# Expert tail, last scatter, second norm and router of a decoder layer, reordered by halves

### Which function is being tuned?

```python
# 256 tokens, D_MODEL 1024, 64 experts of width 256, 8 chosen per token, one shared expert
x = layer_norm(DEEPNORM_ALPHA * x + mix, ln1_g, ln1_b)
scores = sigmoid(x @ w_router)
choice = scores + router_bias
group_score = sum(top_k(choice.reshape(N, 8, 8), 2)[0], axis=-1)   # the 4 best of 8 groups stay
eidx = top_k(where(emask, choice, -inf), 8)[1]
wts = take_along_axis(scores, eidx)
wts = wts / sum(wts) * 2.5
acc[tok] += swiglu(x[tok], w_gate_e[e], w_up_e[e], w_down_e[e]) * wt   # for every expert e
out = acc + swiglu(x, w_gate_s, w_up_s, w_down_s)
x = layer_norm(DEEPNORM_ALPHA * x + out, ln2_g, ln2_b)
```

### Which lines change?

Six edits. (1) `down_done` counts each half of a down result. (2) The four last pairs stand outside the loop, and the last two gather nothing and form no `pick` or `wpick` for a batch that does not exist. (3) The last scatter goes column half by column half. (4) In the second norm, ScalarE scales the first tile and GpSimd adds its bias; VectorE ends the second tile by halves, and the output leaves by halves. (5) In the first norm the second tile is ended by halves, the router's matmuls wait by halves, and the low parts of x1 are written in four pieces, two of them behind later steps. (6) The last eight matmuls of the shared expert's gate (four chunks of 128, two each in the trace) come behind those of the positions, and `most`, the largest count of an expert, is formed ahead of the weights.

```diff
 # TensorE
         for t in range(TT):
-            pe.wait_ge(ln_vec, LN_TILE * (t + 1))
             for m in range(2):
+                pe.wait_ge(ln_vec, LN_TILE if t == 0 else LN_ALL - 1 + m)
...
-            pe.wait_ge(x1T_act, 2 + t)
-            if t == 1:
-                pe.wait_ge(x1T_vec, 1)
             for k in range(KC):
+                if k == 0:
+                    pe.wait_ge(x1T_vec if t == 1 else x1T_act, 1)
+                if k == 4:
+                    pe.wait_ge(x1T_act, 2 + t)
...
-        for f in range(2):
-            last = shared(0, bank[3][:, f * T:(f + 1) * T], f, slice(0, T))
-        last.then_inc(sh_done, 1)
+        shared(0, bank[3][:, 0:T], 0, slice(0, T))
+        shared(0, bank[3][:, T:2 * T], 1, slice(0, T), range(4))
...
         mm(bank[2][:, 2 * NE:3 * NE], ones_r, selm[:, 1], start=False, stop=True).then_inc(pos_done, 1)
+        shared(0, bank[3][:, T:2 * T], 1, slice(0, T), range(4, KC)).then_inc(sh_done, 1)
...
-        def pair_step(q, i, m, shared_too=False):
+        def pair_step(q, i, m, shared_too=False, gathers=True):
...
-            gather(2 * b)
+            if gathers:
...
+                gather(2 * b)
...
-            gather(2 * b + 1)
+            if gathers:
...
+                gather(2 * b + 1)
...
             for s in range(2):
                 for f in range(2):
                     for a in range(2):
                         last = mm(bank[1 + s][64 * a:64 * a + 64, :], hidT[:, f, 64 * a:64 * a + 64],
                                   ring[:, slot + 3 * a + 2, f * D + s * 512:f * D + (s + 1) * 512],
                                   start=(f == 0), stop=(f == 1))
-            last.then_inc(down_done, 1)
+                last.then_inc(down_done, 1)
...
                     if step == 2:
                         pe.wait_ge(rout_step, ROUT_MOST)
+                        pe.wait_ge(x1lo_set, 4)
...
-            with pe.Fori(2 if shared_too else 0, NE // 8) as i:
+            with pe.Fori(2 if shared_too else 0, NE // 8 - 1) as i:
                 for m in range(4):
                     pair_step(q, i, m)
+            for m in range(4):
+                pair_step(q, NE // 8 - 1, m, gathers=m < 2)
 
         def last_pair(passes):
+            def part(t, s, half):
+                return mm(bank[4 + 2 * t + s][:], drop[:, 1, t * P:(t + 1) * P], yr[:, half, s * 512:(s + 1) * 512],
+                          start=False, stop=False, skip_group_check=True)
+
+            pe.wait_ge(drop_set, passes * PAIRS * 2 + 2)
+            pe.wait_ge(ylo_set, passes * PAIRS * 2 + 1)
+            for t in range(TT):
+                for half in range(2):
+                    part(t, 0, half)
+            pe.wait_ge(yhi_set, passes * PAIRS * 2)
+            for t in range(TT):
+                part(t, 1, 0)
             pe.wait_ge(ylo_set, passes * PAIRS * 2 + 2)
-            pe.wait_ge(drop_set, passes * PAIRS * 2 + 2)
             for t in range(TT):
-                scatter(1, range(4 * t, 4 * t + 4)).then_inc(acc_done, 1)
+                part(t, 1, 1).then_inc(acc_done, 1)
 # ScalarE
+        scores(1)
-        act.wait_ge(ln_vec, 2 * LN_TILE)
+        act.wait_ge(ln_vec, LN_ALL)
         x1_high(1, 0)
-        scores(1)
         x1_high(1, 1)
...
+            for s in range(2):
+                act.wait_ge(down_done, j * 2 + s + 1)
+                A(yr[:, 0, s * 512:(s + 1) * 512], bank[1 + s][:], ACT.Copy,
+                  scale=wslot[:, b:b + 1]).then_inc(yhi_set, 1)
...
         for t in range(TT):
-            deviation(t, ln2_vec, ln2_act)
+            deviation(t, ln2_vec, ln2_act, LN2_TILE)
+            if t == 0:
+                act.wait_ge(ln2_vec, LN2_TILE)
+                act.wait_ge(ln2_act, 2)
+                for n in range(2):
+                    part = slice(n * 512, (n + 1) * 512)
+                    A(x_nat[:, 0, part], x_nat[:, 0, part], ACT.Copy, scale=moment[:, 0, 1:2]).then_inc(ln2_scaled, 1)
 # GpSimd
+        pool.wait_ge(ln2_in, 32)
+        for n in range(2):
+            part = slice(n * 512, (n + 1) * 512)
+            pool.wait_ge(ln2_scaled, n + 1)
+            nc.gpsimd.tensor_tensor(x_nat[:, 0, part], x_nat[:, 0, part], ln2v[:, 1, part], ALU.add).then_inc(
+                ln2_pool, 1)
 # VectorE
+                if t == 0 and by_pool:
+                    continue
                 dve.wait_ge(act_sem, 2 * t + 2)
-                s.did(v.scalar_tensor_tensor(x_nat[:, t], x_nat[:, t], moment[:, t, 1:2], gb[:, 1], ALU.mult,
-                                             ALU.add))
+                for part in (slice(0, D),) if t == 0 else (slice(0, 512), slice(512, D)):
+                    s.did(v.scalar_tensor_tensor(x_nat[:, t, part], x_nat[:, t, part], moment[:, t, 1:2],
+                                                 gb[:, 1, part], ALU.mult, ALU.add))
...
-        x1_low(0)
+        x1_low(0, 0)
+        x1_low(0, 1)
...
-        x1_low(1)
+        x1_low(1, 0)
...
         def weights():
 
+            s.then(v.tensor_reduce(most[:], bank[2][:, 2 * NE:3 * NE], AX.X, ALU.max))
+            s.did(v.tensor_copy(most_i[:], most[:]))
+            assert s.count == ROUT_MOST, s.count
+            x1_low(1, 1)
...
-            if b == 1:
+            if b == 1 and more:
```

More of the change, by code:

```diff
@@ L296, in build @@
     scat_done, acc_done = sem("scat_done"), sem("acc_done")
-    ln2_act, ln2_vec = sem("ln2_act"), sem("ln2_vec")
+    ln2_act, ln2_vec, ln2_scaled, ln2_pool = sem("ln2_act"), sem("ln2_vec"), sem("ln2_scaled"), sem("ln2_pool")
     w_in_v = w_in[0].rearrange("(k p) n -> p k n", p=P)
@@ L383, in build @@
     GATE_ABS, GATE_G, GATE_WIDE, GATE_CUM = 3, 5, 6, 11
-    SCAN_MM, LN_STATS, LN_TILE = 12, 3, 6
+    SCAN_MM, LN_STATS, LN_TILE, LN_ALL, LN2_TILE, LN2_ALL = 12, 3, 6, 13, 5, 12
     GROWS, ATT_VEC, MERGE_VEC = 3, 7, 3
-    ROUT_SEL, ROUT_MOST = 34, 42
+    ROUT_SEL, ROUT_MOST = 34, 37
     PASSES = T // SLOTS
@@ L496, in stream @@
                 load_expert(i * 2 + b, b, (0, 1, 3, 4))
-                sp.wait_ge(down_done, j - 1)
+                sp.wait_ge(down_done, j * 2 - 2)
                 sp.sem_inc(load_turn, 1)
@@ L508, in _ @@
         for t in range(TT):
-            sp.wait_ge(ln2_vec, LN_TILE * (t + 1))
-            sp.dma_start(out[0, t * P:(t + 1) * P, :], x_nat[:, t]).then_inc(out_sent, 16)
-        sp.wait_ge(out_sent, 16 * TT)
+            for n in range(2):
+                if t == 0:
+                    sp.wait_ge(ln2_pool, n + 1)
+                else:
+                    sp.wait_ge(ln2_vec, LN2_ALL - 1 + n)
+                part = slice(n * 512, (n + 1) * 512)
+                sp.dma_start(out[0, t * P:(t + 1) * P, part], x_nat[:, t, part]).then_inc(out_sent, 16)
+        sp.wait_ge(out_sent, 2 * 16 * TT)
     @block.tensor
@@ L878, in pair_step @@
             if not opening:
-                pe.wait_ge(xg_set, q * 68 + n * 4 + 4)
+                pe.wait_ge(xg_set, q * 64 + n * 4 + 4)
             pe.wait_ge(hid_set, j + 1)
@@ L889, in pair_step @@
             last.then_inc(gu_done, 1)
-            pe.wait_ge(pick_set, q * 72 + n * 4 + 6)
-            pe.wait_ge(xg_set, q * 68 + n * 4 + 4 + 2 * b)
-            gather(2 * b)
+            if gathers:
+                pe.wait_ge(pick_set, q * 64 + n * 4 + 6)
+                pe.wait_ge(xg_set, q * 64 + n * 4 + 4 + 2 * b)
+                gather(2 * b)
+            else:
+                pe.wait_ge(pick_set, q * 64 + n * 4 + 4)
             pe.wait_ge(ylo_set, j * 2 + 2)
@@ L903, in pair_step @@
             last.then_inc(hid_turned, 1)
-            pe.wait_ge(xg_set, q * 68 + n * 4 + (5 + 2 * b))
-            gather(2 * b + 1)
+            if gathers:
+                pe.wait_ge(xg_set, q * 64 + n * 4 + (5 + 2 * b))
+                gather(2 * b + 1)
             scatter(1 - b, range(4, 8)).then_inc(scat_done, 1)
@@ L927, in pair_step @@
                                   start=(f == 0), stop=(f == 1))
-            last.then_inc(down_done, 1)
+                last.then_inc(down_done, 1)
         def expert_pass(q, shared_too=False):
-            pe.wait_ge(pick_set, q * 72 + 2)
+            pe.wait_ge(pick_set, q * 64 + 2)
             for step in range(4):
@@ L939, in expert_pass @@
                         pe.wait_ge(rout_step, ROUT_MOST)
+                        pe.wait_ge(x1lo_set, 4)
                     gather(step, bank[step])
                 else:
-                    pe.wait_ge(xg_set, q * 68 + step)
+                    pe.wait_ge(xg_set, q * 64 + step)
                     gather(step)
@@ L949, in expert_pass @@
                         pair_step(q, i, m, shared_too=True)
-            with pe.Fori(2 if shared_too else 0, NE // 8) as i:
+            with pe.Fori(2 if shared_too else 0, NE // 8 - 1) as i:
                 for m in range(4):
                     pair_step(q, i, m)
+            for m in range(4):
+                pair_step(q, NE // 8 - 1, m, gathers=m < 2)
         def last_pair(passes):
+            def part(t, s, half):
```

(82 more changed lines are left out.)

### Where does the old version spend its time?

One profiled execution on the slowest core, in us unless ns is written; L12 is line 12 of the kernel. 1 busy time (PEld: TensorE's weight loads), 2 busy tenths in 40 slices (PEclk: granted clock), 3 DMA queues, 4 the chain that ended last, 5 costly groups with the idle time before them and its releaser, 6 DMA issues.

```text
span 914.2 us, 14208 instructions
## 1 busy us (share of the span) xinstructions
PE 878.1 (96%) x5452; PEld 609.2 (67%) x5454; DVE 362.6 (40%) x726; ACT 315.9 (35%) x596; POOL 126.0 (14%) x60
## 2 busy tenths in 40 slices
PE   7999978999999999989999999999999999999994
PEld 7999978989999899875645445454444545454542
DVE  4798968438332433471221122122222222122215
ACT  4755544356555444351222112222212222121222
POOL 3445301013433444300000000000000000000000
PEclk9999998999999999999999999999999999999998
DMA  9856362086559765476899999999999999999951
GB/s 273 214 148 173 78 157 36 1 215 177 164 159 336 210 185 162 145 311 275 315 411 399 394 377 383 423 422 423 421 423 422 422 422 422 422 422 422 422 223 48
DMA packets 134671, 261.86 MB, mean 286 GB/s; under 512 B 14464, under 2 KB 107360, under 8 KB 110048
## 3 DMA queue, kind: packets, MB, share of 16 engines
q1 hardware_dynamic: 134624, 261.21, 77.2%
HBM read 259.74 MB, written 1.44 MB: 286 GB/s over the span
## 4 chain that ended last, share of the span: by engine, by line
PE 87%; DVE 6%; ACT 2%; issue 2%; SPq 1%; DMA 1%; DVEq 0%; ACTq 0%
PE bank L527 25%; PE bank L886 24%; PE bank L925 13%; PE bank L857 8%; PE bank L865 7%; DVE wlo L1323 1%; PE bank L708 1%; PE bank L713 1%; SPq L433 1%; DMA mixw<-in_w_in 1%; PE bank L902 1%; PE bank L897 1%; PE bank L809 1%; PE bank L849 1%; PE bank L600 1%
## 5 line engine op out<-in xcount | busy, mean ns | idle before, releaser
L886 PE MATMUL bank<-ring,xg 128*64 128x512 f32 x1024 | 225.3, 592 | 0.0
L527 PE MATMUL bank<-xhi,whi 128*128 128x256 f32 x576 | 168.3, 292 | 6.8 <-DVE wlo L1323 5.7
L886 PEld LDWEIGHTS bank<-ring,xg 128*64 128x64 f32 x1024 | 74.4, 137 | 144.8 <-issue 144.7
L527 PE MATMUL bank<-xhi,wlo 128*128 128x256 f32 x576 | 163.5, 284 | 0.0
L527 PE MATMUL bank<-xlo,whi 128*128 128x256 f32 x576 | 163.5, 284 | 0.0
L1279 POOL TENSOR_TENSOR wlo<-mixw,whi 128x1024 fp32r<-128x1024 f32 x48 | 117.3, 2444 | 240.5 <-ACT whi L990 214.6
L990 ACT ACTIVATE whi<-mixw 128x1024 fp32r<-128x1024 f32 x96 | 101.2, 1056 | 72.9 <-PE bank L527 65.6
L925 PE MATMUL bank<-ring,hidT 128*64 128x512 f32 x512 | 116.9, 598 | 1.3 <-issue 1.3
L527 PEld LDWEIGHTS bank<-xhi,whi 128*128 128x128 f32 x576 | 111.0, 193 | 8.2 <-issue 3.4
L1691 DVE SCALAR_TENSOR_TENSOR yr<-bank,wslot,yr 128x512 fp32r<-128x512 f32 x64 | 45.1, 747 | 168.9 <-ACT yr L1257 168.9
L527 PEld LDWEIGHTS bank<-xlo,whi 128*128 128x128 f32 x576 | 111.2, 193 | 0.2
(11 more groups left out here) (277 smaller groups left out, 923.4 us busy)
## 6 DMA issues: line engine op xcount, KB each, us to landing
ring<-in_w_gate_e SPq DMA_DIRECT2D x64, 1024.0 KB, 9.2
ring<-in_w_up_e SPq DMA_DIRECT2D x64, 1024.0 KB, 11.2
ring<-in_w_down_e SPq DMA_DIRECT2D x64, 1024.0 KB, 11.0
mixw<-in_w_in SPq DMA_DIRECT2D x72, 512.0 KB, 4.9
mixw<-in_w_branch_b SPq DMA_DIRECT2D x8, 512.0 KB, 3.9
mixw<-in_w_branch_a SPq DMA_DIRECT2D x8, 512.0 KB, 3.9
mixw<-in_w_out SPq DMA_DIRECT2D x8, 512.0 KB, 3.7
x_nat<-in_x SPq DMA_DIRECT2D x2, 512.0 KB, 4.0
```

What stands on the lines that cost most here:

```text
L527: last = mm(dst, left[l], right[r], start=start and n == 0, stop=stop and n == 2, skip_group_check=True)
L886: last = mm(bank[0][64 * a:64 * a + 64, :], tokens[:, k, 64 * a:64 * a + 64], ring[:, slot + 3 * a:slot + 3 * a + 2, k * FE:(k + 1) * FE], ...
```

### How fast was the old version?

| | us |
|---|---|
| median of 3 runs | 918.86 (917.45 to 919.33) |
| the profiled execution's own time | 916.09 |
| its span in the profile | 914.2 |
| TensorE busy | 878.1 (96%) |
| VectorE busy | 362.6 (40%) |
| ScalarE busy | 315.9 (35%) |
| GpSimd busy | 126.0 (14%) |

### What did the forecast say?

TensorE was taken to bound the expert pairs, VectorE the router and what follows the last pair. Router 1.3, pairs 4.1, scatter 1.5 and norm 1.2 sum to 8.1 us, giving 910.8 us, 8 chances in 10 for 908.3 to 913.6 us.

### What happened to the run time?

The edit saved 0.78% of the run time.

The kernel after takes 910.96 us (median of 4 runs, 910.31 to 911.64), the kernel before beside it 918.33 us. The ratio is 0.9922 with a 95% interval of 0.9897 to 0.9947: 0.5% to 1.0% faster, 7.4 us between the medians. The profiled execution took 911.34 us, its span is 909.5 us.

The account below looks back on a forecast made before the run.

Parts of the forecast that it names:

- the gathers of the last two pairs: Last two expert pairs: four gathers leave TensorE's path, 4.2 us, less perhaps 0.1 us for new waits; 4.1 us counted.
- Router: Router: split low half of x1 and moved shared matmuls start gathers at about 402.6 instead of 403.87; 1.3 us gained.
- Last scatter: Behind the last pair: VectorE's second pass stops queueing, one matmul of about 0.4 us precedes the first accumulation; 1.5 us gained.
- The counted halves: Down result counted twice, within the last scatter's 1.5 us: VectorE's second pass, 0.71 us, no longer queues behind the first.
- Second norm: Norm after the scatter: first tile's 1.28 us pass leaves VectorE, store ends perhaps 0.4 us sooner, 0.4 us subtracted; net 1.2 us.
- The way to no gain: Expert pairs: counting the down result twice causes a small wait, 0.35 us in 28 pairs, 9.8 us, giving 920.6 us.
- The other fear: Expert code outside the loop: it could stall too, for a microsecond or two.

### Why was the prediction right in its sum and wrong in one step?

The forecast was 910.8 us and the measured time is 910.96 us, but the closeness is partly luck. Cut at the same points, the two profiles give 5.74 us less time, where the forecast had 8.1 us: 0.35 us more than forecast in the router, 0.33 us less in the pairs, 2.55 us less in the last scatter, 0.17 us more in the second norm. The medians are 7.4 us apart, with an interval of 4.9 to 9.5 us, and the executions differ by up to 3.9 us ahead of any edited code; what the medians show beyond the 5.74 us has no cause in the edits that these runs show.

**Main cause: the gathers of the last two pairs.** Their four gathers, 2.11 us in each pair, were all on TensorE's path, with weights already there. The forecast took 4.1 us. The stretch of the pairs fell by 3.77 us, and with these gathers left out alone the kernel took 912.90 us against 917.31 us, with the same 3.77 us. A pair lost 1.89 us and not 2.11 us: the two transposes behind the gate and up matmuls now take 0.37 us instead of 0.22, and those before the last scatter 0.28 instead of 0.22. In the kernel before, the first gather behind the gate matmuls took 1.16 us and the second 0.95 us; whichever operation came first behind those matmuls took 0.15 to 0.21 us longer than its like elsewhere.

**Router.** Splitting VectorE's low parts of x1 and moving shared matmuls was to give 1.3 us; it gave 1.65 us, and the same edits alone gave 1.69 us, with 914.65 us against 917.31 us. Counted from the first norm's statistics, the gathers started 1.09 us sooner in the chain of waits, close to the 1.27 us forecast. The rest is the stop in their middle, which I counted at nothing: sixteen gather matmuls took 2.18 us behind it, while all 32 in one run take 3.83 us. None of it came back later as a wait for weights: the pairs took 490.80 us with the router changed and 490.77 us without.

**Last scatter: the step that failed.** The forecast was that VectorE's second pass would no longer queue and that of the 1.21 us of scatter ahead of the first statistics only one matmul of about 0.4 us would be left: 1.5 us sooner. Measured from the last down matmul, the statistics started at 4.65 us instead of 3.60 us, 1.05 us later: a miss of 2.55 us. The step took for granted that TensorE is free to scatter once its down matmuls end. Between the two lies a branch on the largest count of an expert, and TensorE stood still for 2.7 us there. In the kernel before, TensorE waited 2.3 us for VectorE there anyway, and whatever the branch took, at most those 2.3 us, was out of sight behind it. The new order then made it dearer: 7 matmuls, 1.87 us, stand ahead of the first statistics instead of 4, 1.21 us, which pays only if the first ones run early.

That the stop comes from the branch is shown: with TensorE's branch taken out, the stop was 0.01 us and the statistics started at 2.35 us. That reading the count and comparing it do not make the stop by themselves, and that it takes the jump to code behind the passes for fuller experts, is shown by turning the condition, so that the scatter follows the branch at once: 0.01 us and 2.34 us, with the reading and the comparison still there. But the reading has a part in it where there is a jump: with the count read behind the first eight pairs, the stop was 1.08 us instead of 2.7 us, and the pairs paid nothing for it (486.97 us). An order in which the jump begins only once the count is read would explain both; it is argued, not shown.

How long the jump takes, and what it waits for, stays open. The stop was 2.7 us in the kernel after, 1.08 us with the count read early, and at most 1.55 us with the old order of the scatter, each in one profiled execution, and no run moved only the place of the jump's target. The Trainium skill (Runtime: NRT & Kernel Launch, Instruction fetch mechanics) says that a taken branch whose target is outside the pages held forces a fetch of that page by DMA before the engine can go on. The turned condition agrees with it, and so does the profile's queue of instructions, q8: two packets start 1.7 us before the last down matmul ends in the kernel after, and none stands in the 16 us before the scatter where the branch is taken out. Yet these two packets have landed some 2.6 us before the scatter starts, so no run here shows the fetch itself as what TensorE waited for. The Trainium skill (Advanced Engine Details and Errata, Control Flow Timing) puts a compare-and-branch at about 108 ns. The stop of 2.7 us is some 25 times that, and with the condition turned the same comparison cost no more than the 0.01 us that was left.

**The counted halves.** With the old order of the scatter put back, the statistics started at 2.85 us: VectorE's second pass no longer queued behind the first, and the 0.71 us forecast for it measured 0.75 us. With the order by halves and the branch taken out (2.35 us) another 0.5 us came, 1.25 us in all where 1.5 us was forecast: the statistics then started 0.83 us behind VectorE's second pass, where the forecast had about 0.4 us.

**Second norm.** The forecast was 1.2 us, of 1.28 us for the pass given to ScalarE and GpSimd, 0.4 us for the store and 0.4 us lost, which add up to 1.28 us. The stretch was 1.37 us shorter; no run changed the second norm alone, but every kernel with this edit took 10.2 to 10.3 us for it and every kernel without it 11.6 us. The second tile's statistics started 3.02 us after the first's instead of 4.30 us, and its last pass 3.02 us after that instead of 2.93 us. This pass cost 1.54 us in two halves, against 1.28 us whole, and the store ended 2.63 us after it instead of 3.07 us. GpSimd needed 1.27 us for each half and was done at 905.66 us, before VectorE at 906.87 us, so it did not set the end.

**The way to no gain** was a small wait in every pair from counting the down result twice. With that edit in, the pairs took 487.00 us, and with only the gathers left out 487.00 us too: it costs nothing. The other fear, a stop in code written out behind the loop, did not come in the pairs either. The stop came behind them, at a branch that the kernel before already had, and I had not asked what hid it.

### What carries over to other kernels?

Before work is moved ahead of a wait, look at what the engine itself does in that gap: a branch there costs nothing while the engine waits longer for another, and shows once that wait is shortened: here it was hidden before, and a stop of 2.7 us after. Put the path that is nearly always taken directly behind the condition, and the rare one in the other arm: here that alone brought the norm 2.3 us forward. When a result is split so that early parts can go early, keep the old order in mind: if the early start does not come, the interleaved order delays the first consumer.

### What did the runs show of the hardware?

- With the same reading and comparison of a count, TensorE stood still for 0.01 us where the code went straight on and for 2.7 us where it jumped past a block that was not run; with the count read long before, the stop at the jump was 1.08 us. The granted clock was 1.00 in all of these stretches, so the clock has no part in it.
- The profile shows code being brought in as packets of queue q8. Two of them had landed some 2.6 us before TensorE went on in the kernel after, so a stop at a jump can be longer than the transfer that comes with it.
- The same stretch repeats closely from execution to execution: the pairs took 486.96 to 487.00 us in six kernels that share them, and the changed router 20.09 to 20.14 us. The start of the first norm's second tile moved from 386.18 to 390.08 us with the same code ahead of it. Differences under 2 us are better read from stretches than from the whole time.
